# Long convolutions in 64x64 blocks on four array quarters

### What does this kernel compute?

```python
k_f = two_sided_spectrum(hyena_filters(L, fw1, fb1, fw2, fb2, fw3, fb3, ffreq, fw_out))
y = v
for o in range(HYENA_ORDER):
    y = gates[o] * fft_conv(y, k_f[:, o], hyena_d[o])

def two_sided_spectrum(h):
    L = h.shape[0]
    k_fwd, k_bwd = h[:, :, 0], h[:, :, 1]
    k_full = jnp.concatenate([k_fwd, jnp.zeros_like(k_fwd[:1]), k_bwd[:0:-1]], axis=0)
    return jnp.fft.rfft(k_full, n=2 * L, axis=0)

def fft_conv(u, k_f, d):
    L = u.shape[1]
    u_f = jnp.fft.rfft(u, n=2 * L, axis=1)
    y = jnp.fft.irfft(u_f * k_f[None], n=2 * L, axis=1)[:, :L]
    return y + u * d
```

### What was edited?

Blocks of one frequency are 64x64 now, and each goes to one quarter of the array: even blocks straight (rows 0 to 63 to outputs 0 to 63, rows 64 to 127 to 64 to 127), odd ones crossed, into another bank. The filter's spectrum is made twice from the same tile, once with real part first (`kn`) and once with imaginary part first (`kx`), and stays in PSUM; the data's spectrum is made last in every group of eight blocks and copied to SBUF, by ScalarE for even and VectorE for odd blocks. VectorE multiplies it with both filter spectra, and the inverse adds the products in PSUM, with two matmuls per 64x64 block. The filter's own blocks alternate between straight and crossed banks. The data's first step takes the data as the stationary operand, 64 rows at a time, and its shuffle is done by 32 transposes of 128x128 per job (`dturn`) in place of a store and loads through DRAM. `ainv` writes the two halves of its output with stationary operands of 64 columns. The filter's shuffle has two DRAM tiles in turn, GpSimd has no more part in the convolutions, the rows of the data are stored in another order, and some loads of the next stage move.

```diff
-    k["k_wk"] = wk
...
+    k["k_wk"] = np.concatenate([wk, np.roll(wk, 64, 0)], 1)
+    wa = wk[:64].reshape(64, 32, 4).transpose(0, 2, 1).reshape(64, 128)
+    k["k_wa"] = np.concatenate([wa, wa], 0)
+    k["k_wai"] = wai
...
+            straight = np.concatenate([real, -real], 0)
+            crossed = np.concatenate([imag, imag], 0)
+            if b == 0 and q == 0:
+                straight[32], crossed[0], crossed[32] = imag[0], 0.0, 0.0
+            half = q ^ b % 2
+            back[64 * half:64 * half + 64, b, 0], back[64 * half:64 * half + 64, b, 1] = straight, crossed
...
     f("kgen", 0)
     f("da", 0)
+    f("dturn", 0)
     f("kgen", 1)
-    f("kspec", 0)
-    f("da", 1)
     for i in range(8):
-        f("db", i)
         if 0 < i < 7:
             f("ainv", i - 1)
-        f("binv", i)
-        if 0 < i < 7:
+        f("spec", i)
+        if i < 7:
             f("da", i + 1)
-        if i < 7:
-            f("kspec", i + 1)
         if i < 6:
             f("kgen", i + 2)
+        if i < 7:
+            f("dturn", i + 1)
...
-    L.KT, L.AK = view("hy_kt", al(4096), 32, 128), view("hy_ak", al(4096), 32, 128)
-    L.KR, L.KI = view("hy_kr", al(4096), 32, 128), view("hy_ki", al(4096), 32, 128)
-    L.AD, L.DD, L.T2 = view("hy_ad", al(4096), 32, 128), view("hy_dd", al(4096), 32, 128), view("hy_t2", al(4096), 32, 128)
+    L.F, L.AK = view("hy_f", al(4096), 32, 128), view("hy_ak", al(4096), 32, 128)
+    L.KS, L.PB = view("hy_ks", al(4096), 32, 128), view("hy_pb", al(4096), 8, 512)
+    L.CH, L.DD, L.T2 = view("hy_ch", al(4096), 4096), view("hy_dd", al(4096), 32, 128), view("hy_t2", al(4096), 32, 128)
     L.T2_last = view("hy_t2_last", c.R0 + 6144, 32, 128)
-    L.WX = view("hy_wx", al(4096), 32, 128)
+    L.WX = view("hy_wx", al(4096), 32, 96)
     high = [view(f"hy_dec{4 + q}", al(512), 512) for q in range(4)]
-    L.WI = view("hy_wi", al(4096), 32, 128)
+    L.WI = view("hy_wi", al(4096), 64, 64)
...
+    def k_load(i, g):
         if i:
-            for g in range(4):
...
+            e.wait_ge(*L.pe["kx", i - 1, g])
         e.wait_ge(*L.k_st[i, 3])
-        for g in range(4):
...
+        e.dma_start(L.KS[:, 8 * g:8 * g + 8, :], L.SH[i % 2][8 * g:8 * g + 8, :, :].rearrange("b q n -> q b n")).then_inc(*L.k_ld[g].up(i))
...
+    def spectrum_half(i, g):
+        e.wait_ge(*L.pe["db", i, g])
+        e.activation(spectrum(c, g, 0), quad(c.banks["db", i, g, 0]), ACT.Copy).then_inc(*c.by_act.up(("db", i, g, 0)))
...
+            to = L.CH.rearrange("p (s n b) -> p n s b", s=4, b=32)
+            for jg in range(4):
+                e.wait_ge(*L.pe["da", i, jg])
+                for h in range(2):
+                    n2 = 16 * h + 4 * jg
+                    e.activation(to[:, n2:n2 + 4, :, :], c.banks["da", i, h, jg].rearrange("p (n s b) -> p n s b", n=4, s=4), ACT.Copy) \
+                        .then_inc(*c.by_act.up(("da", i, h, jg)))
             if i == 0:
                 hy_decay(e, c, 1, range(8))
-        elif name == "kspec":
...
+        elif name == "dturn":
+            for g in range(0, 8, 2):
+                hy_turned(e, c, i, g)
+                e.activation(flat(L.DD[:, 4 * g:4 * g + 4, :]), c.banks["dt", i, g][:, :], ACT.Copy).then_inc(*c.by_act.up(("dt", i, g)))
...
-        elif name == "kspec":
...
+                    e.tensor_tensor(L.F[0:1, 0, :], L.F[0:1, 0, :], L.dr[0:1, i % 2, :], ALU.add).then_inc(*L.dr_add.up(i))
+        elif name == "dturn":
+            for g in range(1, 8, 2):
+                hy_turned(e, c, i, g)
+                e.tensor_copy(flat(L.DD[:, 4 * g:4 * g + 4, :]), c.banks["dt", i, g][:, :]).then_inc(*c.by_dve.up(("dt", i, g)))
+        elif name == "spec":
+            for g in range(4):
+                if g >= 2 or i:
+                    e.wait_ge(*(L.pe["binv", i, g - 2] if g >= 2 else L.pe["binv", i - 1, g + 2]))
                 e.wait_ge(*L.pe["db", i, g])
-                p, dd = c.banks["db", i, g], flat(L.DD[:, 4 * g:4 * g + 4, :])
-                e.tensor_tensor(kr, p[:, :], kr, ALU.mult).then_inc(*L.kfix.up((i, g, "rr")))
-                e.tensor_tensor(dd[64:128, :], p[0:64, :], ki[0:64, :], ALU.mult).then_inc(*L.kfix.up((i, g, "ri")))
-                e.tensor_tensor(dd[0:64, :], p[64:128, :], ki[64:128, :], ALU.mult).then_inc(*c.by_dve.up(("db", i, g)))
+                e.tensor_copy(spectrum(c, g, 1), quad(c.banks["db", i, g, 1])).then_inc(*c.by_dve.up(("db", i, g, 1)))
+                for m, k in enumerate(("kn", "kx")):
+                    e.wait_ge(*L.pe[k, i, g])
+                    for h in (1, 0):
+                        if m == 0:
+                            e.wait_ge(*(c.by_dve if h else c.by_act)["db", i, g, h])
+                        e.tensor_tensor(quad(L.PB[:, product_slot(g, m, h), :]), spectrum(c, g, h), quad(c.banks[k, i, g, h]), ALU.mult) \
+                            .then_inc(*c.by_dve.up((k, i, g, h)))
...
-def hy_pool(e, c):
...
+def spectrum(c, g, h):
+
+    return c.hy.DD[:, 8 * g + h:8 * g + 8:2, :]
+
+
+def quad(v):
+    return v.rearrange("p (b n) -> p b n", b=4)
+
+
+def product_slot(g, m, h):
+
+    return 4 * (g % 2) + 2 * m + h
 
 
...
-    for g in range(8):
-        p = take_bank(e, c, ("kg", i, g))
+    for g in range(0, 8, 2):
+        straight, crossed = take_bank(e, c, ("kg", i, g)), take_bank(e, c, ("kg", i, g + 1))
+        for j in range(4):
+            js = slice(j * 128, (j + 1) * 128)
+            for h in range(2):
+                rr = slice(64 * h, 64 * h + 64)
+                t = e.matmul(straight[rr, js], L.G[rr, 4 * g + j, :], L.WP[rr, od, cs], start=True, stop=True)
+            if j == 3:
+                t.then_inc(*L.pe.up(("kg", i, g)))
+            for h in range(2):
+                rr, other = slice(64 * h, 64 * h + 64), slice(64 - 64 * h, 128 - 64 * h)
+                t = e.matmul(crossed[other, js], L.G[rr, 4 * g + 4 + j, :], L.WP[rr, od, cs], start=True, stop=True)
+        t.then_inc(*L.pe.up(("kg", i, g + 1)))
+
+
+def hy_pe(e, c):
+    L = c.hy
+
+    def halves(name, i, g, data, at):
+        p = [take_bank(e, c, (name, i, g, h)) for h in range(2)]
         for j in range(4):
             for h in range(2):
-                rr = slice(64 * h, 64 * h + 64)
...
+                b = 8 * g + 2 * j + h
+                for q in range(2):
+                    rr, to = slice(64 * q, 64 * q + 64), slice(64 * (q ^ h), 64 * (q ^ h) + 64)
+                    t = e.matmul(p[h][to, j * 128:(j + 1) * 128], L.WX[rr, b, at:at + 64], data[rr, b, :], start=True, stop=True)
+        t.then_inc(*L.pe.up((name, i, g)))
+
+    def inverse(i, g):
+        p = [take_bank(e, c, ("bi", i, g, h)) for h in range(2)]
+        e.wait_ge(*c.by_dve["kx", i, g, 0])
+        if i == 0 and g == 0:
+            e.wait_ge(*L.wi_ld[0])
+        for j in range(4):
+            js = slice(j * 128, (j + 1) * 128)
+            for m in range(2):
+                for h in range(2):
+                    b = 8 * g + 2 * j + h
+                    for q in range(2):
+                        rr, to = slice(64 * q, 64 * q + 64), slice(64 * (q ^ h), 64 * (q ^ h) + 64)
+                        t = e.matmul(p[h][to, js], L.WI[rr, 2 * b + m, :], L.PB[rr, product_slot(g, m, h), js], start=m == 0, stop=m == 1)
+        t.then_inc(*L.pe.up(("binv", i, g)))
 
...
-                e.matmul(p[:, :], L.WK, flat(hy_filter_home(L, i)[:, 4 * g:4 * g + 4, :]), start=True, stop=True).then_inc(*L.pe.up(("wk", i, g)))
...
+                e.matmul(p[:, :], L.WK[:, g % 2, :], flat(L.F[:, 4 * g:4 * g + 4, :]), start=True, stop=True).then_inc(*L.pe.up(("wk", i, g)))
         elif name == "da":
             if od == 0:
                 e.wait_ge(*L.u_ld[i % 2][i])
             else:
                 e.wait_ge(*c.by_dve["ai", i - 2, 3])
-            for e_ in range(2):
...
+            for jg in range(4):
+                p = [take_bank(e, c, ("da", i, h, jg)) for h in range(2)]
+                for j in range(4):
+                    for h in range(2):
+                        rr, at = slice(64 * h, 64 * h + 64), (4 * jg + j) * 128
+                        t = e.matmul(p[h][:, j * 128:(j + 1) * 128], L.U[rr, i % 2, at:at + 128], L.WA[rr, :], start=True, stop=True)
+                t.then_inc(*L.pe.up(("da", i, jg)))
+        elif name == "dturn":
+            e.wait_ge(*c.by_act["da", i, 1, 3])
             for g in range(8):
-                p = take_bank(e, c, ("db", i, g))
-                e.wait_ge(*L.a_ld[g // 2][i])
+                p = take_bank(e, c, ("dt", i, g))
                 for j in range(4):
-                    bk = 4 * g + j
...
+                    t = e.transpose(p[:, j * 128:(j + 1) * 128], L.CH[:, 4 * g + j::32], c.ident)
+                t.then_inc(*L.pe.up(("dt", i, g)))
+        elif name == "spec":
+            for g in range(4):
                 if i == 0 and g == 0:
-                    e.wait_ge(*L.wi_ld[0])
...
+                    e.wait_ge(*L.wx_ld[0])
+                e.wait_ge(*L.k_ld[g][i])
```

(197 more changed lines are left out.)

70 lines of the change are left out of this document (5 added, 65 removed).

### What does the profiler show before the change?

How to read it: one execution, slowest core, us unless ns; L and a number is a source line. 1 busy time by engine, 2 the same in 40 slices (tenths; PEclk the granted TensorE clock), 3 DMA queues, 4 the chain that set the end, 5 groups by cost and what they waited for, 6 DMA issues and landing times. The chain is left out here.

```text
span 4387.9 us, 61807 instructions
## 1 busy us (share of the span) xinstructions
PE 4188.3 (95%) x24154; PEld 3414.2 (78%) x24154; DVE 2730.1 (62%) x4306; ACT 1755.9 (40%) x3389; POOL 663.5 (15%) x308
## 2 busy tenths in 40 slices
PE   6999999999999999999989989999999999999699
PEld 5888888889888877788767768877787787777577
DVE  6788888874666642135466767656556556466587
ACT  5111111111466641112366655554545446455540
POOL 3111111110333321111011111233000000000021
PEclk9999999999999999999999999999999999999899
DMA  5111111122544431112289883488666566555653
GB/s 186 44 53 53 53 53 53 53 65 80 192 134 125 130 136 40 65 52 75 104 284 291 290 299 124 144 271 282 232 219 198 169 209 200 185 190 186 221 175 132
DMA packets 514986, 663.40 MB, mean 151 GB/s; under 512 B 60476, under 2 KB 407424, under 8 KB 491274
## 3 DMA queue, kind: packets, MB, share of 16 engines
q1 hardware_dynamic: 465402, 573.45, 40.5%
q10 hardware_dynamic: 49296, 86.00, 5.2%
HBM read 441.98 MB, written 217.38 MB: 150 GB/s over the span
## 5 line engine op out<-in xcount | busy, mean ns | idle before, releaser
L229 PE MATMUL ps<-hh,wsplit 128*128 128x512 f32 x2048 | 817.6, 399 | 4.4 <-DVE hl L953 3.3
L230 PE MATMUL ps<-hl,wsplit 128*128 128x512 f32 x2048 | 814.2, 398 | 0.0
L231 PE MATMUL ps<-hh,wsplit 128*128 128x512 f32 x2048 | 808.7, 395 | 0.0
L982 DVE SCALAR_TENSOR_TENSOR conv_acc<-conv_in,pcol,conv_acc 128x1024 f32<-128x1024 f32 x480 | 687.9, 1433 | 14.8
L229 PEld LDWEIGHTS ps<-hh,wsplit 128*128 128x128 f32 x2048 | 387.0, 189 | 104.1 <-issue 7.5
L230 PEld LDWEIGHTS ps<-hl,wsplit 128*128 128x128 f32 x2048 | 389.6, 190 | 93.7 <-issue 4.3
L231 PEld LDWEIGHTS ps<-hh,wsplit 128*128 128x128 f32 x2048 | 385.7, 188 | 87.9
L221 POOL TENSOR_TENSOR wsplit<-wraw,wsplit 128x1024 fp32r<-128x1024 f32 x72 | 201.1, 2802 | 1337.1 <-ACT wsplit L216 1337.1
L3862 PE MATMUL ps<-h_hi,w 128*128 128x512 f32 x896 | 377.5, 421 | 9.5 <-POOL w L3047 5.1
L3863 PE MATMUL ps<-h_lo,w 128*128 128x512 f32 x896 | 357.4, 399 | 0.0
L3864 PE MATMUL ps<-h_hi,w 128*128 128x512 f32 x896 | 356.4, 398 | 0.0
(11 more groups left out here) (426 smaller groups left out, 8716.2 us busy)
## 6 DMA issues: line engine op xcount, KB each, us to landing
w<-w_split_tiles SPq DMA_DIRECT2D x108, 1024.0 KB, 5.4
wraw<-in_w_in SPq DMA_DIRECT2D x72, 512.0 KB, 3.8
w_split_tiles<-w SPq DMA_DIRECT2D x36, 1024.0 KB, 6.7
sh<-hy_ak ACTq DMA_DIRECT2D x48, 512.0 KB, 4.1
g_tiles<-b_ost SPq DMA_DIRECT2D x80, 256.0 KB, 5.7
w_raw<-in_w_in SPq DMA_DIRECT2D x36, 512.0 KB, 4.8
wo_raw<-in_w_out SPq DMA_DIRECT2D x32, 512.0 KB, 7.7
sh<-hy_ad ACTq DMA_DIRECT2D x32, 512.0 KB, 9.7
```

Of the source, the lines that this page charges most:

```text
L229: e.matmul(p[:, :], wh, c.HH[tb][:, k, :], start=k == 0, stop=False)
L230: e.matmul(p[:, :], wh, c.HL[tb][:, k, :], start=False, stop=False)
L231: t = e.matmul(p[:, :], wl, c.HH[tb][:, k, :], start=False, stop=k == 7)
L982: e.scalar_tensor_tensor(v, a[:, h * 1024 + j:(h + 1) * 1024 + j], c.convw(j, ch), v, ALU.mult, ALU.add) \
```

### How long did it take before?

| what | before |
|---|---|
| median of three runs | 4396.98 us |
| profiled execution | 4389.72 us |
| its span | 4387.9 us |
| TensorE matmul busy | 4188.3 us (95%), 24154 instructions |
| VectorE busy | 2730.1 us (62%) |
| ScalarE busy | 1755.9 us (40%) |
| GpSimd busy | 663.5 us (15%) |
| DMA | 663.40 MB, 151 GB/s in the mean |
| mean granted TensorE clock | 0.981 |

### Did it help?

New time over old: 1.0124, so slower.

The kernel takes 4448.66 us after the change (median of four runs, 4446.09 to 4461.43) against 4397.15 us before on the same chips: a ratio of 1.0124, 95% interval 1.0102 to 1.0146. It is slower by 51.5 us: inside the range that was given, 4280 to 4460 us, and on the side that had a chance of 0.33.

The account below looks back on a forecast made before the run. TensorE was taken to bound the long convolutions: its matmuls fall from 358 to 266 us (92 less), 25 us of waits go, 40 us come back, net about 77 us less: 4320 us, range 4280 to 4460.

Parts of the forecast that it names:

- the side that had a chance of 0.33: Whole kernel: the outcome that it gets slower; chance 0.33, against 0.62 for faster and 0.05 for within 0.2%.
- 25 us of old waits: TensorE's waits before the data spectrum (8.6 us) and before the inverse blocks (16.2 us) were to fall away.
- new waits for the products: Long convolutions: products following a faster TensorE through eight banks were to put back 40 us.
- the matmuls that the prediction summed to 266 us: TensorE, eight jobs: filter blocks and three spectra 118 us, inverse 59, first and last steps 29 and 28, transposes 32.
- Four quarters at once: Quarter matmuls on TensorE: a record was to take about 29 ns, against 57.5 with two quarters at work.
- The other side of the prediction: TensorE starts matmuls in order, only two quarters overlap, records stay at 57.5 ns, terms reach 443 us: about 4455 us.
- The transposes: Data shuffle on TensorE: 256 transposes at 123 ns each were to add 32 us.
- the data shuffle through DRAM was worth only its waits: Long convolutions: taking the data shuffle out of DRAM was to gain mostly its waits, 8.6 us before the data spectrum.

### Why was the prediction wrong?

The prediction said 4320 us, faster; the kernel took 4448.66 us against 4397.15 before, inside the range of 4280 to 4460 us but slower. Its order of reasoning was: TensorE bounds the stage of the long convolutions; a record (a float32 matmul leaves two) on one array quarter costs about 29 ns with all four quarters at work, half of what it costs with two, which takes 92 us off; 25 us of old waits fall away; 40 us come back as new waits for the products.

**Main cause.** The new waits were the term that failed: put at 40 us, they measured 108.7. In the change the data spectrum is the last thing that TensorE makes in a group, VectorE can't multiply before it is there, and TensorE's next filter spectra need the banks that these products free. So the two engines take turns: TensorE waited 79.2 us before the filter spectra and 29.5 us before the inverse, 108.7 us for VectorE, while VectorE itself was busy 23.57 us of 60 in a window of the stage. With the data spectrum made first in every group, ScalarE's copy of it ahead of its other work, and not one operation added or left out, those waits fell to 3.7 us and the kernel took 4348.12 us, 1.1% under the kernel before the change (ratio 0.9891, 0.9877 to 0.9906). Between 4320 and 4448.66 us lie 129 us. The waits are 69 of them (108.7 less 40); the matmuls that the prediction summed to 266 us took some 328, 62 more, and by the estimate below 39 of these came with the waits, through the clock.

**A part of it was ScalarE's order.** Twice in each of six of the eight jobs ScalarE did eight decay activations, 2.44 us, between the end of the data spectrum and its copy of one half of it. With the copy put ahead of them alone, the kernel took 4414.74 us, 33.9 us less than with the change. With the inverse moved behind the data spectrum and ScalarE's copy first of all, it took 4361.22 us. The three orders take 34, 87 and 100.5 us off the time of the change, and 26, 72 and 105 us off its waits for VectorE.

**The waits cost twice.** After a wait of 4.47 us TensorE ran the next 3.40 us at a granted clock of 0.50, 1.2 GHz, then at 1.00. From the change to the order with the data first, TensorE's idle time before the spectra and the inverse fell by 77 us, to 31.7 us whatever its cause, and the busy time of the filter spectra and the inverse by 14.7 and 9.7 us for the same matmuls: 101 us in all, close to the 100.5 measured. (The data spectrum took 2.8 us more and the data's first step 2.3 us less.) The clock can account for these 24 us: 77.7 us of the busy time of the two groups ran at 0.50 in the change and 19.6 with the data first, and since 64 records take 3.4 us there and 1.8 at 1.00, about half of the difference, 29 us, is what that should give back (an estimate). The Trainium skill says in "TensorE: Matmul & The Clock Gate", Part 1, that the throttled state is the default and activity releases it; the trace agrees, with 0.50 behind the wait. The quarter matmuls don't lower it: with the data first the clock was 1.00 in 60 us with 1156 records, more than the 858 of a window at 0.89 in the change.

**Four quarters at once: right at the full clock, too good as a mean.** Behind no wait, 64 records of the filter spectra in the change take 1.80 us from the first start to the next group's first, 28 ns each, at a granted clock of 1.00. With all blocks of the spectra and the inverse put on two quarters the record took 57.6 ns and the kernel some 92 us more (by the ratios to the kernel before). The Trainium skill, "TensorEngine Tiling (Array Packing)", section Tiling Modes, says that different tiles can load weights and multiply in parallel; the trace agrees. But the filter blocks, the spectra, the inverse and the data's first and last step, 358 us before, were to take 266 us together with the new transposes; in the change they took about 328 us, most of the difference in the filter spectra (86.7 instead of 59) and the inverse (79.3 instead of 59), where the waits and the low clock are: half of the 77.7 us at 0.50, 39 of the 62 us, by the same estimate. What makes up the rest was not taken apart; with the data first the mean record of the filter spectra still took 35 ns.

**The other side of the prediction had the time right and the cause wrong.** It said 4455 us if TensorE started matmuls in order and only two quarters overlapped. The time came out 6 us from that, but records at 28 ns refute the cause; an agreement of times proved nothing here, and only the idle column of the trace told the two apart.

**What was right.** The transposes cost 31.9 us, as summed (32). The DMA share of the stage fell from 0.91 to 0.52 and the kernel got no faster, as it should if the data shuffle through DRAM was worth only its waits; no run changed the shuffle alone. The wait for it of 8.6 us is gone, and in its place TensorE waits for ScalarE's copies, 4.8 us before the transposes and 8.0 us before the last step, which the prediction did not count.

**Open.** With the data first, 27 us of gaps remain for which the profile names no cause. Of these, 20.9 us end 1.26 to 1.55 us after a 16 KB block of instructions has landed, and with the inverse last all 12 such gaps do (1.22 to 1.55 us). The stage takes 57 such blocks where the kernel before took 24, so TensorE probably ran out of instructions; no run tried it. Behind the stage 7 of the 64 us by which the next stage starts later (2696.35 instead of 2632.50 us) are made up for, and that was not followed either.

### What carries over to other kernels?

When a faster engine and a slower helper share a ring of buffers, don't count the helper's busy time: write down the order in which the ring's slots come free, and look for a turn in which each waits for the other. The input that all consumers of a group need comes first in the group, and its copy comes first in every engine's program. A pause of some microseconds costs more than itself where the clock falls with it.

### What did the runs show of the hardware that was not expected?

- Both records of a float32 matmul go to one quarter, one behind the other, and still four quarters ran at once: 114 ns a record on the full array (58.4 us / 512), 57 on two quarters (118.0 us / 2048), 28 on four (1.80 us / 64).
- With straight blocks issued ahead of crossed ones, TensorE started crossed records while six straight records ahead of them in the program had not begun. The Trainium skill, "TensorE: Matmul & The Clock Gate", Part 3, The mechanism, says that matmuls start strictly in program order; by these start times, on different quarters, they don't, and the measurement decides.
- With waits for other engines gone, gaps came up on the quarter matmuls, 27 us in the kernel with the data first; 20.9 us of them end 1.26 to 1.55 us after a 16 KB block of instructions has landed. When the same matmuls took 57 ns a record, with 57 blocks as well, one gap of 2.3 us was left, and it ends at a matmul that waits for a load of data.
